# A transformer step on one Trainium2 core: the two score maps of each differential-attention head issued block by block in turn

## The chip, the cores and the metric

The kernel runs on one core of one Trainium2 chip. The metric is device time in microseconds (us), less is better. The time of the kernel before is the median of three runs.

## The reference

Two layers of a decoder are computed for a prompt of 1040 tokens and for 8 sample sequences of 4 tokens each. The change touches one place in the second layer: the differential attention of the prompt. Its core in the reference is this:

```
kc2 = kc.reshape(kc.shape[:3] + (2, DC))                       # DC = 64
s = jnp.einsum('bqhcd,bshcd->bhcqs', qc, kc2).astype(f32) * DC ** -0.5
p = jax.nn.softmax(jnp.where(mask, s, -jnp.inf), axis=-1)
a = p[:, :, 0] - lam * p[:, :, 1]
oc = jnp.einsum('bhqs,bshe->bqhe', a.astype(vc.dtype), vc)
```

Each of the 4 heads has two score maps, c = 0 and c = 1. Each map is a product over only 64 channels, has its own softmax, and the two are then subtracted. The other 4 heads of the layer are indexer-selected attention with 128 channels: per query, the 256 best positions are found by a search over the bits of a score. The sample group does the same against 2048 cached positions, which are read page by page.

## The kernel before

The whole layer step is a row of stages, each an own block of instructions for all engines, so that each stage begins where the last one ends. The stage `attention` (L1717) holds everything named above. Its work is laid out by hand in steps. Query tiles of 128 rows are taken in the order `tiles` = 0, 1, 8, 7, 6, 5, 4, 3, 2, and a tile attends to the positions up to its own end: `width(m)` is 128, 256, 1040, 1024, 896, 768, 640, 512 and 384. Steps 0 to 35 are (tile, head) for the four differential heads, the steps after them those of the selected attention. Steps are called "heads" below: head 12 is the first head of the tile that is 1024 wide.

Scores go to PSUM, to `ps_s`, which is four banks: two regions of 1024 columns (two banks each). Every piece of score work is a unit with a number n and uses region n % 2; a unit over 1024 columns takes both. Before a unit may write, `region_free(n)` waits until unit n - 2 has been read out (`consumed`), and also n - 1 where one of the two is wide. A differential head is two units, one a map. Between heads stand units of the sample group: `sidx`, `ssum` and `part`, which use the same regions.

Within a step the engines do this:

- TensorE: the scores of head i (`head_scores`, `scores`), a small count product (L2063), the transposes of the probabilities of head i - 1 (`head_out`, L2118), sample work (L2036, L2053, L2102, L2140, L2160), and the products of head i - 1 with the values (`values`, L2128).
- VectorE: the two row maxima of head i (`maximum`, L2567), sample work (L2463, L2466), one bit of the search over all rows (`search`, L2482), and the mixing of the two maps (`mix`, L2585).
- ScalarE: the two exponentials of head i (`softmax`, L2269), the copies of the transposes (L2300), its part of the search (L2344), copies of sample scores out of PSUM (L2281, L2255), the outputs.
- SyncE and GpSimd fetch cache pages into a ring (L1959, L1962).

VectorE starts a maximum when the semaphore `s_done` has counted that unit. In `scores` a map is written in blocks of up to 512 columns: the columns below the diagonal, then the 128 diagonal columns, then a bfloat16 product with the identity (L2023) that adds the causal mask to the diagonal block. The score products use the partitions of their own map: rows 0 to 63 of the array for c = 0, rows 64 to 127 for c = 1. The mask product uses all 128 rows. A float32 product shows as two weight loads and two matmul records in the trace.

In the index units that stand ahead of step 0 the four indexer heads too have 64 channels, and unit after unit alternates between partitions 0 to 63 and 64 to 127; these have no mask product.

Of the kernel before, what the change touches and what calls it, by code (L numbers as in the profile page):

```python
# [40 lines left out]
DC = 64  # L41
# [1675 lines left out]
def attention(nc, const, a, new, q_all, kc_t, v_c, kd_t, v_d, qi_t, ki_t, w_i, neg_lam):  # L1717
# [3 lines left out]
    with ExitStack() as ctx:  # L1721
        def sb(name, shape, dt=F32):
            return ctx.enter_context(nc.sbuf_tensor(f"a_{name}", shape, dt))
# [3 lines left out]
        def sem(name):  # L1727
            used.append(sems.enter_context(nc.semaphore(f"a_{name}")))
            return used[-1]
# [7 lines left out]
        def first(m):  # L1737
            return tiles[m] * P

        def qrows(m):  # L1740
            return P if tiles[m] < NT - 1 else PTAIL

        def width(m):
            return min((tiles[m] + 1) * P, TP)

        def indexed(m):
            return width(m) > TOPK
# [14 lines left out]
        ident_b = sb("ident_b", [P, P], mybir.dt.bfloat16)  # L1762
        neg_b = sb("neg_b", [P, P], mybir.dt.bfloat16)
# [27 lines left out]
        ps_s = ctx.enter_context(nc.psum_tensor("a_pss", [P, 4 * 512], F32))  # L1791
# [3 lines left out]
        s_done, max_done, exp_done, relu_done, relu_used, picked = (  # L1795
            sem(x) for x in ("s_done", "max_done", "exp_done", "relu_done", "relu_used", "picked"))
# [28 lines left out]
        def arrived(n):  # L1825

            return 16 * sum(PER[loads[i][0]] for i in range(n % RC, n + 1, RC))
# [69 lines left out]
        def wide(n):  # L1897
            return span(n) > 1024

        def region(n):  # L1900
            return 0 if wide(n) else (n % 2) * 1024

        def head_units(m, hd):

            return [u_no[("diff", m, hd, c)] for c in range(2)] if hd < 4 else [u_no[("dsa", m, hd - 4, 0)]]
# [5 lines left out]
        for i in range(len(steps) + 1):  # L1911
            if i:
                m, hd = steps[i - 1]
                turn_list += [(m, hd, b0, min(4, nblocks(m) - b0)) for b0 in range(0, nblocks(m), 4)]
                outs.append((m, hd))
            if i in TURN_AT:
                s, q = TURN_AT[i]
# [62 lines left out]
        def _(pe):  # L1980
            def consumed(n):

                if n < 0:
                    return
                kind = units[n][0]
                if n in k_no:
                    pe.wait_ge(exp_done, k_no[n] + 1)
                elif n in r_no:
                    pe.wait_ge(relu_done, r_no[n] + 1)
                elif kind == "sidx":  # L1990
                    pe.wait_ge(srelu_done, 2 * units[n][2] + units[n][1] + 1)
                elif kind == "ssum":
                    pe.wait_ge(sc_out, units[n][1] + 1)
                else:
                    pe.wait_ge(scopied, part_no[units[n][1:3]] + 1)

            def region_free(n):
                consumed(n - 2)
                if wide(n) or (n and wide(n - 1)):
                    consumed(n - 1)  # L2000

            def scores(n):
                kind, m, h, c = units[n]
                r, w, o = qrows(m), width(m), region(n)
                q = slice(first(m), first(m) + r)
                region_free(n)
                mask = kind == "dsa" and indexed(m)
                d0 = w if mask or kind == "index" else first(m)
                cuts = [(k0, min(512, d0 - k0)) for k0 in range(0, d0, 512)] + ([(d0, w - d0)] if d0 < w else [])
                for k0, kw in cuts:  # L2010
                    out, k = ps_s[0:r, o + k0:o + k0 + kw], slice(k0, k0 + kw)
                    if kind == "dsa":
                        lhs, rhs = q_all[:, 4 + h, q], kd_t[:, k]
                    elif kind == "diff":
                        lhs, rhs = q_all[c * DC:(c + 1) * DC, h, q], kc_t[c * DC:(c + 1) * DC, h, k]
                    else:
                        p = slice((h % 2) * 64, (h % 2) * 64 + 64)
                        lhs, rhs = qi_t[p, h // 2, q], ki_t[p, k]
                    diag = k0 == d0
                    mm = pe.matmul(out, lhs, rhs, start=True, stop=not (mask or diag))  # L2020
                    if mask or diag:
                        bias = mask_sb[m][0:r, k] if mask else neg_b[0:r, 0:kw]
                        mm = pe.matmul(out, ident_b[0:r, 0:r], bias, start=False, stop=True)  # L2023
                mm.then_inc(s_done, 1)

            def sample_index(n):
                _, g, c, _ = units[n]
                o = region(n)
                region_free(n)
                for j in range(4):  # L2030
                    i = at[("ik", 2 * c + g, 0, j)]
                    pe.wait_ge(slot_in[i % RC], arrived(i))
                for k0 in range(0, 1024, 512):
                    for j in range(4):
                        i = at[("ik", 2 * c + g, 0, j)]
                        mm = pe.matmul(ps_s[32 * j:32 * j + 32, o + k0:o + k0 + 512], qix[:, 4 * g + j, :],  # L2036
                                       ring[0:64, i % RC, k0:k0 + 512], start=True, stop=True)
                if c:
                    for j in range(4):
                        mm = pe.matmul(ps_s[32 * j:32 * j + 32, 1024:1024 + KL], qix[:, 4 * g + j, :], new["ki"][:], start=True, stop=True)  # L2040
                mm.then_inc(s_done, 1)
# [140 lines left out]
            def head_scores(m, hd):  # L2182

                if hd == 4 and indexed(m):
                    pe.wait_ge(picked, col_of[m] + 1)
                for n in head_units(m, hd):
                    scores(n)

            for i in range(len(steps) + 1):
                ahead = N_DIFF <= i < len(steps) - 1  # L2190
                if i <= N_DIFF:
                    head_scores(*steps[i])
                if 0 < i - SAMPLE_FROM <= len(BITS) + 1:
                    sample_total(i - SAMPLE_FROM - 1, out_no[steps[i - 1]])
                if i:
                    head_out(*steps[i - 1])
                if ahead and not fills(i):
                    head_scores(*steps[i + 1])
                if i in INDEX_AT:
                    for g in range(2):  # L2200
                        sample_index(u_no[("sidx", g, INDEX_AT[i], 0)])
                if i in SUM_AT:
                    sample_sum(u_no[("ssum", SUM_AT[i], 0, 0)])
                if i in VALUE_AT:
                    part_values(*VALUE_AT[i])
                if i in TURN_AT:
                    part_turn(*TURN_AT[i])
                if i in SCORE_AT:
                    part_scores(u_no[("part",) + SCORE_AT[i] + (0,)])
                if i:  # L2210
                    if i > SAMPLE_FROM:
                        pe.wait_ge(total_read, min(i - SAMPLE_FROM, len(BITS) + 1))
                    values(*steps[i - 1])
                if ahead and fills(i):
                    head_scores(*steps[i + 1])
                for m, part in OUT_AT.get(i, []):
                    outputs(m, part)
# [18 lines left out]
        def _(act):  # L2236
# [11 lines left out]
            def sample_index(n):  # L2248

                _, g, c, _ = units[n]  # L2250
                o, w = region(n), span(n)
                act.wait_ge(s_done, n + 1)
                if c:
                    act.wait_ge(s_done, u_no[("ssum", 0, 0, 0)] + 1)
                nc.scalar.activation((p_s, p_s2)[g][:, 0:w], ps_s[:, o:o + w], ACT.Relu, scale=64 ** -0.5).then_inc(srelu_done, 1)  # L2255
# [16 lines left out]
            def part_copy(n):  # L2272

                _, s, q, _ = units[n]
                half, c0, w = piece(s, q)
                act.wait_ge(s_done, n + 1)
                if s == 0:
                    act.wait_ge(s_done, u_no[("ssum", 1, 0, 0)] + 1)
                else:
                    act.wait_ge(turned, t_no[("tail", s - 1, 0)] + 1)  # L2280
                nc.scalar.activation((p_s, p_s2)[half][:, c0:c0 + w], ps_s[:, region(n):region(n) + w], ACT.Copy).then_inc(scopied, 1)  # L2281
# [678 lines left out]
```

## Time and profile before

| | |
|---|---|
| median of 3 runs | 3921.81 us (3919.21 to 3923.44) |
| span of the profiled execution | 3920.0 us |
| own time of the profiled execution | not listed; the median lies 1.8 us above the span |
| TensorE busy | 3437.7 us, 88% |
| VectorE busy | 1920.0 us, 49% |
| ScalarE busy | 1151.1 us, 29% |
| GpSimd busy | 964.0 us, 25% |

All times in the profile are counted from the start of the span. PE is TensorE's matmuls, PEld its weight loads, DVE is VectorE, ACT ScalarE, POOL GpSimd. PEclk is the share of TensorE's full clock (2.4 GHz) that was granted; 0.50 is its lower level, 1.2 GHz. The differential steps lie between 2294 and about 2739 us.

### The profile page before, as it was taken

The numbers are of one execution on the slowest core, as the hardware profiler recorded it, in microseconds if no ns is written. First come the engines' busy times: TensorE is split into PE (matmuls) and PEld (weight loads), VectorE is DVE, ScalarE is ACT, GpSimd is POOL, SyncE is SP. The second block draws the span as 40 slices with busy tenths as digits, with TensorE's granted clock in tenths as the row PEclk, the third lists the DMA queues.
The fourth block names the chain that finished last, engine by engine and source line by source line (L and its number), as shares of the span: only waits on it lengthen the run. The fifth ranks groups of instructions, "written<-read, shape, count | busy, mean of one in ns | idle before, by whom it ended". The sixth has DMA issues, their size and how long they took to land. (4 is left out here: it accounts for less than half of the span.)

```text
span 3920.0 us, 51832 instructions
## 1 busy us (share of the span) xinstructions
PE 3437.7 (88%) x18171; PEld 2812.6 (72%) x18171; DVE 1920.0 (49%) x3309; ACT 1151.1 (29%) x2082; POOL 964.0 (25%) x922
## 2 busy tenths in 40 slices
PE   4988989986889999999799767885898799999998
PEld 2766766664789999888677623553366699999786
DVE  3244451222655555354444656899224655554343
ACT  3222122222511111143322245673354311111232
POOL 0000000001433444333111231121343344443332
PEclk7988999995989999999899866896898899999999
DMA  3101101101511111255221114463434311111454
GB/s 88 33 23 33 33 24 38 39 12 52 182 50 46 43 48 43 85 159 156 95 71 47 30 45 146 136 222 112 133 98 152 113 43 48 43 43 40 141 167 137
DMA packets 156853, 318.40 MB, mean 81 GB/s; under 512 B 24757, under 2 KB 77030, under 8 KB 156666
## 3 DMA queue, kind: packets, MB, share of 16 engines
q1 hardware_dynamic: 132218, 261.22, 21.2%
q0 software_dynamic: 16384, 44.06, 3.5%
q10 hardware_dynamic: 8064, 10.77, 0.9%
q8 instruction: 100, 1.64, 0.2%
q14 instruction: 87, 0.71, 0.1%
HBM read 287.49 MB, written 28.47 MB: 81 GB/s over the span
## 5 line engine op out<-in xcount | busy, mean ns | idle before, releaser
L57 PE MATMUL f_ps<-h,up_w 128*128 128x384 f32 (+1 forms) x2112 | 689.8, 327 | 5.8 <-PEq L244 5.8
L58 PE MATMUL f_ps<-h,up_w 128*128 128x384 f32 (+1 forms) x2112 | 687.7, 326 | 0.0
L59 PE MATMUL f_ps<-h,up_w 128*128 128x384 f32 (+1 forms) x2112 | 685.9, 325 | 0.0
L57 PEld LDWEIGHTS f_ps<-h,up_w 128*128 128x128 f32 x2112 | 397.9, 188 | 6.1 <-issue 6.1
L58 PEld LDWEIGHTS f_ps<-h,up_w 128*128 128x128 f32 x2112 | 398.7, 189 | 0.0
L59 PEld LDWEIGHTS f_ps<-h,up_w 128*128 128x128 f32 x2112 | 398.2, 189 | 0.0
L1348 POOL TENSOR_TENSOR up_w<-up_w,f_one 128x1024 fp32r<-128x1024 f32 x84 | 201.5, 2398 | 561.5 <-PE f_ps L59 561.5
L57 PE MATMUL d_psy<-d_w,d_l 128*128 128x512 f32 x780 | 304.0, 390 | 0.0
L59 PE MATMUL d_psy<-d_w,d_l 128*128 128x512 f32 x780 | 303.5, 389 | 0.0
L58 PE MATMUL d_psy<-d_w,d_l 128*128 128x512 f32 x780 | 303.5, 389 | 0.0
L817 PE MATMUL r_psp<-h_t,r_w 128*128 128x384 f32 (+1 forms) x768 | 255.8, 493 | 30.0 <-ACT r_q L999 20.7
L821 PE MATMUL r_psp<-r_w,h_t 128*128 128x256 f32 (+1 forms) x1152 | 272.8, 390 | 0.0
L392 POOL CAST r_l<-mix_t 128x384 fp32r<-128x384 f32 (+1 forms) x24 | 15.1, 628 | 1006.8 <-issue 957.1
L817 PEld LDWEIGHTS r_psp<-h_t,r_w 128*128 128x128 f32 x768 | 153.8, 204 | 123.5 <-ACT r_q L999 21.0
L821 PEld LDWEIGHTS r_psp<-r_w,h_t 128*128 128x128 f32 (+1 forms) x1152 | 208.7, 187 | 39.5 <-issue 0.3
L1350 POOL TENSOR_TENSOR up_w<-up_w,up_w 128x1024 fp32r<-128x1024 f32 x84 | 209.3, 2491 | 6.6
L1370 ACT ACTIVATE f_gate<-f_ps 128x384 f32<-128x384 f32 x132 | 60.9, 461 | 492.7 <-PE f_ps L59 492.7
L1380 ACT ACTIVATE f_cv<-f_cv,f_cb 128x384 f32<-128x384 f32 x132 | 79.1, 599 | 394.3 <-DVE f_cv L1423 394.3
L57 PE MATMUL p_ps<-p_w,p_h 128*128 128x512 f32 (+2 forms) x432 | 166.1, 385 | 25.5 <-DVE p_h L1667 14.0
L473 DVE TENSOR_TENSOR d_w<-down_stage,d_w 128x1024 fp32r<-128x1024 f32 x66 | 96.3, 1458 | 173.4 <-ACT d_w L412 160.1
L1431 DVE TENSOR_TENSOR a_t<-f_cv,f_ps 128x384 f32 x132 | 67.7, 513 | 216.5 <-PE f_ps L59 216.5
L59 PEld LDWEIGHTS d_psy<-d_w,d_l 128*128 128x128 f32 x780 | 146.4, 188 | 30.6
(461 smaller groups left out, 6398.3 us busy)
## 6 DMA issues: line engine op xcount, KB each, us to landing
up_w<-in_w_up SPq DMA_DIRECT2D x88, 512.0 KB, 3.5
down_stage<-in_w_down SPq DMA_DIRECT2D x68, 512.0 KB, 3.7
d_w<-in_w_down SPq DMA_DIRECT2D x64, 512.0 KB, 3.7
r_w<-in_w_rec SPq DMA_DIRECT2D x16, 1024.0 KB, 5.7
a_ring<-in_pool_ck POOLq DMA_DIRECT2D x64, 256.0 KB, 4.6
a_ring<-in_pool_ck SPq DMA_DIRECT2D x64, 256.0 KB, 4.5
a_ring<-in_pool_cv SPq DMA_DIRECT2D x64, 256.0 KB, 4.5
a_ring<-in_pool_cv POOLq DMA_DIRECT2D x64, 256.0 KB, 4.7
```

The lines of the kernel that those rows point to most:

```text
L57: pe.matmul(out, lhs[0], rhs[0], start=first, stop=False)
L58: pe.matmul(out, lhs[0], rhs[1], start=False, stop=False)
L59: return pe.matmul(out, lhs[1], rhs[0], start=False, stop=last)
L392: nc.gpsimd.tensor_copy(l2[:, s % depth, 0, 0:n], act_t(k, t0, n)).then_inc(l_high, 1)
L473: nc.vector.tensor_tensor(w2[:, s % depth, 1, :], w_sb[s % 2][:], w2[:, s % depth, 0, :].bitcast(F32), ALU.subtract).then_inc(w_split, 1)
L817: mm = pe.matmul(ps_p[:, g % 2, 0:tw], w_sb[:, 0, k, (i // 3) * P:(i // 3 + 1) * P], h_t[:, k, t0:t0 + tw], start=(k == 0), stop=(k == KD ...
L821: mm = pe.matmul(ps_p[0:rows_of(m), g % 2, 0:2 * P], h_t[:, k, m * P:m * P + rows_of(m)], w_sb[:, 1, k, :], start=(k == 0), stop=(k == KD ...
L1348: nc.gpsimd.tensor_tensor(w2[:, two, 0], w_sb[:], one[:].unsqueeze(1).to_broadcast([P, KD, P]), ALU.mult).then_inc(high_done, 1)
L1350: nc.gpsimd.tensor_tensor(w2[:, two, 1], w_sb[:], w2[:, two, 0].bitcast(F32), ALU.subtract).then_inc(split_done, 1)
L1370: ins = nc.scalar.activation(gate[:, 2 + t0:2 + t0 + wp], ps[:, c, 0, 0:wp], ACT.Copy)
L1380: nc.scalar.activation(cv[:, t0:t0 + w], cv[:, t0:t0 + w], ACT.Silu, bias=cb[:, 3:4]).then_inc(silu_done, 1)
L1431: ins = nc.vector.tensor_tensor(a_t[:, bass.ds(j * T + t0, wp)], cv[:, t0:t0 + wp], ps[:, c, 1, 0:wp], ALU.mult)
```

## The change

A new function writes both maps of a head. It waits for both regions, issues each block of columns first for map 0 and then for map 1, and ends with the two mask products, which count `s_done` up one after the other. It is used for the differential heads whose tile is at most 1024 wide: 32 of the 36. The tile that is 1040 wide (heads 8 to 11) and all other units stay as they were.

```
+            def map_scores(m, h):
+
+                r, w, q = qrows(m), width(m), slice(first(m), first(m) + qrows(m))
+                both = head_units(m, h)
+                for n in both:
+                    region_free(n)
+                d0 = first(m)
+                cuts = [(k0, min(512, d0 - k0)) for k0 in range(0, d0, 512)] + [(d0, w - d0)]
+                for k0, kw in cuts:
+                    for c, n in enumerate(both):
+                        d = slice(c * DC, (c + 1) * DC)
+                        pe.matmul(ps_s[0:r, region(n) + k0:region(n) + k0 + kw], q_all[d, h, q], kc_t[d, h, k0:k0 + kw],
+                                  start=True, stop=k0 < d0)
+                for n in both:
+                    pe.matmul(ps_s[0:r, region(n) + d0:region(n) + w], ident_b[0:r, 0:r], neg_b[0:r, 0:w - d0],
+                              start=False, stop=True).then_inc(s_done, 1)
+
...
                 if hd == 4 and indexed(m):
                     pe.wait_ge(picked, col_of[m] + 1)
+                if hd < 4 and width(m) <= 1024:
+                    map_scores(m, hd)
+                    return
                 for n in head_units(m, hd):
                     scores(n)
```

## Rows read from the trace of the kernel before

**Rows 1.** Busy time, share of the span and instructions, from the page.

```profile
PE 3437.7 (88%) x18171; PEld 2812.6 (72%) x18171; DVE 1920.0 (49%) x3309; ACT 1151.1 (29%) x2082; POOL 964.0 (25%) x922
```

**Rows 2.** Windows: from:to, length, busy us of each engine, PEclk, DMA share.

```profile
2450.00:2512.00 62.00, 54.40 (x327) 36.20 (x323) 49.04 (x119) 35.64 (x70) 6.58 (x12) 0.76 0.30 102
2512.00:2666.00 154.00, 127.99 (x931) 78.82 (x923) 144.02 (x378) 112.79 (x235) 35.08 (x64) 0.91 0.65 215
```

**Rows 3.** VectorE's waits from 2294, 2383, 2448, 2600 us: total, times, longest.

```profile
DVE a_stat L2567 <- PE a_pss L2023: 63.7, 20, 24.8
...
DVE a_stat L2567 <- PE a_pss L2023: 22.6, 7, 5.2
...
DVE a_stat L2567 <- PE a_pss L2023: 9.8, 6, 2.7
...
DVE a_stat L2567 <- PE a_pss L2023: 1.0, 2, 0.6
```

**Rows 4.** Timeline, two index units of 1024 columns: start, us, engine, line, [idle before <-releaser].

```profile
2263.00 3.79 PE L2020 MATMUL a_pss<-ki_t,qi_t 64*128 64x512 f32 x8 [1.21 <-ACT a_p L2246]
2266.78 1.94 ACT L2246 ACTIVATE a_p<-a_pss 128x1024 f32<-128x1024 f32 x2 [3.93 <-PE a_pss L2020]
```

**Rows 5.** Timeline, head 13 and what follows; the last row is head 14's.

```profile
2467.88 1.99 PE L2020 MATMUL a_pss<-kc_t,q_all 64*128 64x512 f32 x6
2469.97 1.99 PE L2020 MATMUL a_pss<-kc_t,q_all 64*128 64x512 f32 x6
2470.13 1.22 DVE L2567 TENSOR_REDUCE a_stat<-a_pss 128x1 f32<-128x1024 f32 x1 [2.70 <-PE a_pss L2023]
2471.89 0.23 PE L2023 MATMUL a_pss<-a_neg_b,a_ident_b 128*128 128x128 bf16 x1
2472.15 1.22 DVE L2567 TENSOR_REDUCE a_stat<-a_pss 128x1 f32<-128x1024 f32 x1 [0.80 <-PE a_pss L2023]
...
2483.03 2.36 DVE L2567 TENSOR_REDUCE a_stat<-a_pss 128x1 f32<-128x1024 f32 x2
```

**Rows 6.** Timeline, head 15.

```profile
2491.38 3.78 PE L2020 MATMUL a_pss<-kc_t,q_all 64*128 64x512 f32 x6
...
2495.48 1.22 DVE L2567 TENSOR_REDUCE a_stat<-a_pss 128x1 f32<-128x1024 f32 x1 [2.19 <-PE a_pss L2023]
...
2499.35 1.23 DVE L2567 TENSOR_REDUCE a_stat<-a_pss 128x1 f32<-128x1024 f32 x1 [2.65 <-PE a_pss L2023]
```

**Rows 7.** Timeline, head 5 on TensorE and VectorE.

```profile
2353.39 3.64 PE L2036 MATMUL a_pss<-a_ring,new_qix 64*32 64x512 f32 x16 [17.83 <-DMA a_ring<-in_pool_ik]
2358.45 1.19 PE L2020 MATMUL a_pss<-kc_t,q_all 64*128 64x128 f32 x4 [0.54 <-ACT qi_t L2255]
...
2359.95 0.42 DVE L2567 TENSOR_REDUCE a_stat<-a_pss 128x1 f32<-128x256 f32 x1 [24.80 <-PE a_pss L2023]
2361.27 0.42 DVE L2567 TENSOR_REDUCE a_stat<-a_pss 128x1 f32<-128x256 f32 x1 [0.89 <-PE a_pss L2023]
```

**Rows 8.** Timeline, the two maxima of head 16 and of head 24.

```profile
2510.72 2.09 DVE L2567 TENSOR_REDUCE a_stat<-a_pss 128x1 f32<-128x896 f32 x2
...
2593.02 1.56 DVE L2567 TENSOR_REDUCE a_stat<-a_pss 128x1 f32<-128x640 f32 x2
```

**Rows 9.** Timeline, map 1 of head 6 on TensorE.

```profile
2368.69 0.71 PE L2020 MATMUL a_pss<-kc_t,q_all 64*128 64x128 f32 x4 [2.51 <-DVE a_sc L2466]
```

**Rows 10.** Windows by granted clock, columns as in rows 2.

```profile
2486.70:2507.10 20.40, 18.40 (x59) 13.57 (x60) 14.57 (x40) 16.71 (x30) 0.00 (x0) 0.50 0.00 1
2507.10:2595.90 88.80, 75.29 (x507) 46.15 (x509) 83.93 (x210) 62.73 (x129) 19.73 (x36) 1.00 0.60 199
2595.90:2667.60 71.70, 58.69 (x464) 36.80 (x453) 66.28 (x183) 51.79 (x110) 15.35 (x28) 0.81 0.67 224
```

**Rows 11.** Timeline, TensorE's idle stretches in steps 14 and 26.

```profile
2487.70 3.75 PE L2128 MATMUL a_pso<-v_c,a_a_t 128*128 128x128 f32 x16 [4.68 <-issue]
...
2615.30 3.21 PE L2102 MATMUL a_pss<-a_ring,new_qx 128*32 128x256 f32 x28 [2.27 <-ACT a_p L2269]
```

## The prediction

> **What bounds the kernel now.** I read the page first. TensorE is busy for 88% of the span [rows 1], so it looks as if every TensorE microsecond saved were a microsecond won. That share is an average over stages. The change touches only the differential steps, so I asked for windows over them. There the picture turns: from 2512 to 2666 us (steps 16 to 31) VectorE is busy 144.0 of 154.0 us and TensorE 128.0; from 2450 to 2512 us (steps 12 to 15) TensorE has 54.4 of 62.0 us and VectorE 49.0 [rows 2]. VectorE's search over the bits fills the steps, and TensorE matters only where VectorE has to wait for scores. So the next view is VectorE's waits: in all of 2294 to 2736 us it waited 63.7 us for TensorE's mask product, 20 times, and once 24.8 us [rows 3]. This long one is head 5, where TensorE itself had waited 17.83 us for pages of the cache [rows 7]; no order of matmuls changes it. Last I asked for the same waits in shorter windows. 22.6 us of the 63.7 lie from 2383 to 2448 us, at heads 8 to 11, which are not changed; 9.8 us at heads 12 to 15, and 1.0 us from 2600 to 2665 us [rows 3]. So 63.7 - 24.8 - 22.6 = 16.3 us are left for the 32 changed heads, most of them at heads 12, 13 and 15 [rows 5, 6]. That is the ceiling of a direct gain: 0.4% of the time.
>
> **Does the new order do what it can do?** The same kind of product already runs on two halves of the array in this trace. The two index units at 2263.00 us, one on rows 0 to 63 and one on rows 64 to 127, have 8 records of 512 columns between them and take 3.79 us; ScalarE reads both, one straight after the other, from 2266.78 us [rows 4]. One map of head 15, at the same lower clock, has 6 records that add up to 2048 record-columns and takes 3.78 us [rows 6]. So twice the columns pass in the same time: the halves run at once. Between the maps of a differential head the mask product, on all 128 rows, stands in the way; map 1 begins 2.09 us after map 0 at full clock [rows 5]. The change takes it out of the middle. The Trainium skill (TensorE: Matmul & The Clock Gate, "The mechanism") says that matmuls start and end strictly in program order. By it the second index unit, whose place in the program is behind all four records of the first, could have begun only with the last of these, and the two would have taken nearly seven records' time instead of four; the trace does not agree. By it the sum below would be 2.1 us smaller.
>
> **The change, part by part.** Instructions: none are added or removed (144 score products and 64 mask products stand in the 32 heads, before and after). No DMA moves.
>
> *TensorE's own time.* A head's two maps take as long as one did. At 1024 columns 2.09 us of TensorE fall away, in proportion less for narrow tiles. What comes on top is the second mask product behind the first: between nothing and its 0.23 us [rows 5]; I take 0.1 us, as only its streaming remains exposed.
>
> *What VectorE sees.* Before, the maximum of map 0 ran while TensorE did map 1. Now both are ready together, and the two maxima stand back to back: 2.36 us for 1024 columns [rows 5]. So the gain of a head on which VectorE waits is not 2.09 us. From the start of map 0 to the end of the second maximum:
>
> - Head 13 before: 2472.15 + 1.22 - 2467.88 = 5.49 us. After: 2470.13 - 2467.88 = 2.25, plus 0.1, plus 2.36 = 4.71. Gain 0.8 us. Head 12 has the same two spacings: 0.8 us.
> - Head 15, at half clock: 2499.35 + 1.23 - 2491.38 = 9.20 before; 4.10 + 0.15 + 2.36 = 6.6 after. Gain 2.6 us.
> - Head 5: 2361.27 + 0.42 - 2358.45 = 3.24 before; 1.50 + 0.1 + about 0.8 = 2.4 after [rows 7]. Gain 0.8 us.
> - Heads 25 and 31: their second maxima wait 1.0 us together [rows 3]. These waits go, less 0.1 us at head 31, whose first maximum had no slack. Gain 0.9 us.
>
> Heads 12 and 13 add up, because the start of the next scores hangs, over the exponential and the transposes, on the second maximum of the head before. In all other heads VectorE comes to its first maximum with both maps done, or with map 0 done and map 1 done within the maximum; there the saving is idle time of TensorE. Sum: 0.8 + 0.8 + 2.6 + 0.8 + 0.9 = 5.9 us.
>
> *The wait that is pulled forward.* Map 0 now also waits for the region of map 1, that is, for the unit ahead of it. Queued behind that wait on TensorE are the whole head, the transposes and the values. At head 3 and head 6 that unit is read by VectorE itself, just before its maxima; at head 6 map 1 waited for it until 2368.69 us, with TensorE idle for 2.51 us and map 0 long done [rows 9]. After the change VectorE releases TensorE and then wants a full pair of maps. At head 3 that costs VectorE part of a map, but the wait for cache pages at head 5 swallows it. At head 6 the pair, of 256 columns, is ready about 0.1 us after VectorE wants it: cost 0.1 us. Where ScalarE's copy is the reader (heads 24 to 31), map 0 starts later, but VectorE is still in its search when the pair ends: nothing. That cover is VectorE's search; without it each would cost up to one maximum, 0.8 us. Bounds: 0 and 2 us; I take 0.1.
>
> *The clock.* TensorE's granted clock fell to its lower level after idle stretches: behind the idle 4.68 us ahead of 2487.70 it was 0.50 until 2507.1; an idle of 2.27 us ahead of 2615.30 lies in a stretch in which it went down and up again, 0.81 on average [rows 10, 11]. In steps 16 to 23 the clock was at full for 88.8 us [rows 10]. The change adds up to 1.9 us to TensorE's idle time in each of these steps, so I expect the pattern of the steps after them, where the clock averaged 0.81 [rows 10]. TensorE's work there: 75.3 less about 13.5 us (eight heads) is 61.8 us at full clock, or 76 us at 0.81, still under 88.8. Steps 24 to 31 ran in this pattern and made VectorE wait about 1.3 us in all. I book 1.3 us as the cost; its bounds are 0 and 19 us (below).
>
> Sum: 5.9 - 0.1 - 1.3 = 4.5 us off. The steps behind, up to the end, hang on one another, so a shift is passed on. The span of 3920.0 us becomes 3915.5; the median of the runs lies 1.8 us above the span: 3917.3 us.
>
> **The rivals.**
>
> *The clock makes TensorE the bound (slower).* For: step 15, at half clock, took 15.2 us from first maximum to first maximum (2495.48 to 2510.72), while the eight steps 16 to 23, to 2593.02, take 10.3 us each [rows 6, 8]. With 2.6 us saved a half-clock step would still be 12.6 us, 2.3 more than now. If four of the eight steps fall to it: 9.2 - 5.8 = +3.4, 3925 us. If all eight do: +12.6, 3934 us. It decides for slower from six steps on. Against: narrower tiles than step 15's, and a TensorE that is full gets its clock back (full again from 2507.1 [rows 10]). Chances: 0.12 for about four steps, 0.08 for six or more.
>
> *The other way round (a larger gain).* If the shifted steps keep full clock through step 15, the 5.8 us for which VectorE is idle between 2486.7 and 2507.1 [rows 10] go, in place of 2.6: 4.5 + 3.2 = 7.7 us; and with the waits of head 2, part of the 16.3 us [rows 3], up to 11 us: 3911 to 3914 us. Against: the idle 4.68 us ahead of it come from ScalarE and VectorE, and grow. Chance 0.18.
>
> *The maps do not overlap in the new order.* Then the first maximum comes a map later. Heads 12, 13 and 15 lose 1.1 us each, heads 17, 25, 27, 29 and 31 about 0.6 each, head 5 0.3: +6.6 us, 3928 us. Rows 4 speak against it. Chance 0.07.
>
> *The records of the two maps start strictly in turn.* Then map 1 begins one record late, when map 0's second record begins. A record of 512 columns is 3.79 / 4 = 0.9 us at half clock [rows 4], 0.45 at full. Head 15 loses 0.9, heads 12 and 13 0.45 each, head 5 0.3: 5.8 - 2.1 - 1.3 = 2.4 us off, 3919.4 us. The 3.79 us of rows 4 speak against it. Chance 0.1, beside the 0.45 of my forecast. (This is the order that the skill's page states.)
>
> **How the numbers follow.** A difference of 0.2% (7.8 us) is about what a measurement of this kernel can tell from none. The forecast and the in-turn case, 0.55 together, lie within it, and so do most of the four-step clock case and the serial case, and a part of the larger gain. Faster by over 0.2%: 0.22, from the larger gain and the tail of the forecast. Slower: 0.13. Same: 0.65. The range reaches from the larger gain, 3910.5, to the serial case, 3928; about one in ten is left out at the top and less at the bottom. The likeliest case by itself spans 3913 to 3921.
>
> **What would show it.** In the trace after, a head of 1024 columns should have 12 score records in about 2.1 us at full clock, followed by two mask products; a pair of maxima back to back at heads 12, 13 and 15, with one wait ahead and none between; TensorE's busy time in 2512 to 2666 us lower by 20 to 25 us at the same clock, VectorE's the same; PEclk under 1.00 in steps 16 to 23. TensorE some 40 us less busy and the time nearly unmoved would be the whole story. It would be wrong if steps 16 to 23 grew beyond 10.6 us each, or if step 15 ran at full clock.

## The result and the profile after

| | before | after |
|---|---|---|
| median of the timed runs | 3919.47 us (3917.87 to 3923.44, 13 runs) | 3910.11 us (3906.32 to 3916.0, 13 runs) |
| ratio, 95% interval | | 0.9977 (0.997 to 0.9985) |
| span of the profiled execution | 3920.0 us | 3912.5 us (own time 3914.14) |

The change takes 9.4 us off, just over 0.2%. I had said 3917.3, with a range from 3910.5, and had given "no change" the largest chance. In the changed steps the overlap is the forecast one, and by five profiles of each kernel it is worth 4.3 us there. The rest lies in stages that the change does not touch, and why is not shown.

Of the changed kernel's page, the busy line (answers to [rows 1]; the lines of `map_scores` are L2037 for scores and L2040 for masks, VectorE's maximum is L2587):

```profile
PE 3399.2 (87%) x18160; PEld 2789.2 (71%) x18171; DVE 1918.9 (49%) x3309; ACT 1150.5 (29%) x2082; POOL 962.6 (25%) x922
```

TensorE is 38.5 us less busy, VectorE does the same, and the span fell by 7.5 us. Windows of the changed kernel over the same two stretches as [rows 2] and, in the second fence, over the same steps as [rows 10], which now lie 10.9 us earlier:

```profile
2450.00:2512.00 62.00, 43.01 (x353) 30.70 (x351) 54.03 (x130) 42.73 (x84) 7.02 (x13) 0.83 0.36 123
2512.00:2666.00 154.00, 113.94 (x888) 69.64 (x880) 141.68 (x375) 111.07 (x231) 32.78 (x60) 0.81 0.62 206
```

```profile
2475.80:2496.20 20.40, 11.41 (x60) 9.84 (x62) 17.20 (x45) 19.01 (x34) 0.00 (x0) 0.75 0.04 16
2496.20:2585.00 88.80, 70.05 (x499) 40.07 (x495) 83.62 (x209) 62.60 (x129) 18.57 (x34) 0.88 0.58 187
2585.00:2656.70 71.70, 50.88 (x456) 33.39 (x456) 64.28 (x177) 50.29 (x107) 16.40 (x30) 0.79 0.68 226
```

Two things are to be seen in the granted clock. Around head 15, where it had been 0.50 for all of 20.4 us, it is 0.75: one long spell at 1.2 GHz became short ones (in stretches of 4 us from 2478 us on it is 0.65, 0.92, 0.93, 0.50, 0.72 and 1.00). In steps 16 to 23, where it had been 1.00, it is 0.88; VectorE's busy time there is the same and in this profile it does not wait for scores. In the four later profiles of the changed kernel it waits 0.35 us at head 17.

Timeline of the changed kernel, head 13 on TensorE and VectorE, then the scores of head 15 with the idle time ahead of its values (answers to [rows 5, 6, 11]):

```profile
2460.68 2.00 PE L2037 MATMUL a_pss<-kc_t,q_all 64*128 64x512 f32 x12
2462.60 0.28 PE L2040 MATMUL a_pss<-a_neg_b,a_ident_b 128*128 128x128 bf16 x2
...
2479.61 3.46 PE L2145 MATMUL a_pso<-v_c,a_a_t 128*128 128x128 f32 x16 [5.04 <-issue]
2482.99 2.00 PE L2037 MATMUL a_pss<-kc_t,q_all 64*128 64x512 f32 x12
```

```profile
2462.92 2.36 DVE L2587 TENSOR_REDUCE a_stat<-a_pss 128x1 f32<-128x1024 f32 x2 [2.48 <-PE a_pss L2040]
```

Twelve records take 2.00 us, where six took 1.99 before. The two maxima stand back to back behind one wait. The sums of VectorE's waits for scores over all differential steps of the changed kernel (answers to the first line of [rows 3]):

```profile
DVE a_stat L2587 <- PE a_pss L2040: 36.4, 8, 24.5
DVE a_stat L2587 <- PE a_pss L2023: 22.3, 6, 5.2
```

Together 58.7 us (each wait counted at its full length), where it was 63.7: 5.0 less. The 24.5 is head 5's wait for cache pages, as before; 22.3 is heads 8 to 11, which the change leaves alone. But VectorE also waits for ScalarE's part of the search (`a_run`), once for 2.2 us. First the kernel before, then the changed one, and where the 2.2 us stand, behind the maxima of head 15:

```profile
DVE a_cells L2489 <- ACT a_run L2344: 0.7, 3, 0.3
```

```profile
DVE a_cells L2509 <- ACT a_run L2364: 3.2, 5, 2.2
```

```profile
2495.21 0.17 DVE L2509 TENSOR_TENSOR a_cells<-a_count,a_enough 128x7 int32<-128x7 f32 x1 [2.16 <-ACT a_run L2364]
```

So once the scores of head 15 come early, ScalarE is the one that VectorE waits for (1.3 us in the four later profiles, beside 1.2 us for scores). Head 5 and head 6 in the changed kernel (answers to [rows 7, 9]):

```profile
2348.53 3.64 PE L2053 MATMUL a_pss<-a_ring,new_qix 64*32 64x512 f32 x16 [18.04 <-DMA a_ring<-in_pool_ik]
...
2353.60 1.23 PE L2037 MATMUL a_pss<-kc_t,q_all 64*128 64x128 f32 x8 [0.54 <-ACT qi_t L2275]
...
2363.10 1.21 PE L2037 MATMUL a_pss<-kc_t,q_all 64*128 64x128 f32 x8 [2.43 <-DVE a_sc L2486]
```

```profile
2364.57 0.76 DVE L2587 TENSOR_REDUCE a_stat<-a_pss 128x1 f32<-128x256 f32 x2 [0.69 <-PE a_pss L2040]
```

Head 6's map 0 now waits with map 1, and VectorE waits 0.69 us for the pair (0.1 had been booked). A wait that I had not forecast stands at head 25, again first on TensorE and then on VectorE of the changed kernel. Ahead of them, the same wait for a cache page on TensorE of the kernel before, where VectorE did not have to wait for its first maximum:

```profile
2595.51 3.34 PE L2102 MATMUL a_pss<-a_ring,new_qx 128*32 128x256 f32 x32 [3.10 <-DMA a_ring<-in_pool_ck]
```

```profile
2587.19 3.64 PE L2119 MATMUL a_pss<-a_ring,new_qx 128*32 128x256 f32 x32 [3.93 <-DMA a_ring<-in_pool_ck]
...
2593.24 1.35 PE L2037 MATMUL a_pss<-kc_t,q_all 64*128 64x512 f32 x8
```

```profile
2594.84 1.56 DVE L2587 TENSOR_REDUCE a_stat<-a_pss 128x1 f32<-128x640 f32 x2 [2.90 <-PE a_pss L2040]
```

The steps run earlier, the cache page does not come earlier by as much, and TensorE idles 3.93 us for it instead of 3.10: part of the gain is given back there.

### The profile page after: what moved, and what is told of

It reads as the page before. It is cut to its first block and busy times, and to the rows that moved or that the text cites. A ratio compares the mean times of both kernels' runs of the same rounds, so it can differ in the third digit from the quotient of the medians.

```text
span 3912.5 us, 51851 instructions
## 1 busy us (share of the span) xinstructions
PE 3399.2 (87%) x18160; PEld 2789.2 (71%) x18171; DVE 1918.9 (49%) x3309; ACT 1150.5 (29%) x2082; POOL 962.6 (25%) x922
## 5 line engine op out<-in xcount | busy, mean ns | idle before, releaser
L1431 DVE TENSOR_TENSOR a_t<-f_cv,f_ps 128x384 f32 x132 | 67.8, 513 | 216.5 <-PE f_ps L59 216.5
L1420 DVE SCALAR_TENSOR_TENSOR f_cv<-f_gate,f_cb,f_cv 128x384 f32<-128x384 f32 x132 | 167.9, 1272 | 4.7
```

Of the source, the lines that this page charges most:

```text
L1420: nc.vector.scalar_tensor_tensor(out=out, in0=gate[:, t0 + 1:t0 + 1 + w], scalar=cb[:, 1:2], in1=out, op0=ALU.mult, op1=ALU.add).then_inc( ...
L1431: ins = nc.vector.tensor_tensor(a_t[:, bass.ds(j * T + t0, wp)], cv[:, t0:t0 + wp], ps[:, c, 1, 0:wp], ALU.mult)
```

## The experiments

The timed kernels below were run five rounds each, beside the kernel before. A stage's length is the distance between the first maxima of two heads in the timeline. Single runs of one kernel scatter by about 3.5 us (standard deviation; 2.0 to 5.2 from kernel to kernel), so a median of 11 runs is good to some 1.5 us.

**The same kernels again.** `alt_again` is the changed kernel, `before_again` the kernel before, both with no edit.

> The changed kernel itself, once more. The first measurement gave 9.4 us off (ratio 0.9977); my sum gave 4.5 us off. Theory A (the sum is right, the rest is chance): about 0.9985 here, 5 to 6 us off. Theory B (the gain is real and larger than the sum): 0.9977 again. The profile tells how much of a difference of two spans comes from stages that the change does not touch; in the first pair it was 5.0 of 7.5 us.

> The kernel before, unchanged, as if it were a change: the control. Ratio 1.000 with its interval around 1, and a second profile of the old order. If the old order is sensitive to the lower clock, this profile has spells of it in steps 16 to 23 and VectorE waits of 2 us or more there, which the first profile (full clock for 88.8 us) did not have. If it is not, steps 16 to 31 take 121.0 us again.

Measured: 3912.41 against 3920.75 us, ratio 0.9979 (0.997 to 0.9988), and 3920.0 against 3921.21, ratio 0.9998 (0.9989 to 1.0007). The result repeats, and the kernel before against itself gives nothing. The profiles agree about the steps: heads 0 to 35 took 435.4 and 435.0 us before, 431.7 and 430.1 after.

**No overlap: `late_done`.** The order of before, with both regions awaited ahead and both maps counted at the end (the second argument of `scores` is by how much `s_done` is counted up). It has the early waits and the late count of the change, but neither its order nor the overlap.

```
+                if hd < 4 and width(m) <= 1024:
+                    for n in head_units(m, hd):
+                        region_free(n)
+                    for c, n in enumerate(head_units(m, hd)):
+                        scores(n, 2 * c)
+                    return
```

> The order of before (map 0, its mask, map 1, its mask), but both regions are awaited ahead and both maps are counted as done only after the second: what the change would be without any overlap on TensorE. My serial rival: 1.1 us lost at each of heads 12, 13 and 15, about 0.6 each at 17, 25, 27, 29, 31 and 0.3 at head 5, 6.6 us in all: 3926 us against 3919.5, ratio 1.0017. If counting late costs nothing because VectorE is behind anyway: 1.000.

Measured: 3934.41 against 3921.21 us, ratio 1.0035 (1.0023 to 1.0046). Heads 0 to 35 took 449.1 us. Head 13 in its timeline, on TensorE and VectorE:

```profile
2469.82 1.99 PE L2020 MATMUL a_pss<-kc_t,q_all 64*128 64x512 f32 x6
2471.74 0.23 PE L2023 MATMUL a_pss<-a_neg_b,a_ident_b 128*128 128x128 bf16 x1
2471.90 1.99 PE L2020 MATMUL a_pss<-kc_t,q_all 64*128 64x512 f32 x6
```

```profile
2474.15 2.36 DVE L2574 TENSOR_REDUCE a_stat<-a_pss 128x1 f32<-128x1024 f32 x2 [4.17 <-PE a_pss L2023]
```

So showing VectorE both maps only at the end, with the early waits, costs 13 us (I had worked out 6.6 for this case). In the profiles the changed steps take 449.1 us so, 435.1 before and 430.8 with the overlap (means of five): it costs 14 and the overlap pays back 18. The change is the difference of two larger amounts.

**Only the waits: `early_wait`.** The order and the counting of before; both regions awaited ahead of map 0.

```
+                if hd < 4 and width(m) <= 1024:
+                    for n in head_units(m, hd):
+                        region_free(n)
                 for n in head_units(m, hd):
                     scores(n)
```

> The order of before, only that a head waits for both of its regions ahead of map 0. By my sum this costs 0.1 us at head 6 alone, with the other cases covered: ratio 1.000. If the wait is the dearer part of the change (up to one maximum, 0.8 us, at heads 24, 26, 28 and 30): 2 to 3 us slower.

Measured: 3916.83 against 3921.21 us, ratio 0.9991 (0.9982 to 1.0); heads 0 to 35 took 436.2 us in its profile, 1 more than before. In the profile the waits cost 1 us, within the bounds of 0 to 2 and above the 0.1 booked. Nothing in it would make the kernel faster, and yet its runs lie 3.2 us lower on the mean (with an error of about 1.3), which its steps do not show.

**Map by map: `map_by_map`.** The two loops exchanged: all blocks of map 0, all of map 1, then both masks.

```
-                for k0, kw in cuts:
-                    for c, n in enumerate(both):
+                for c, n in enumerate(both):
+                    for k0, kw in cuts:
```

> Map 0 whole, then map 1 whole, then both mask products: the mask product is out of the middle, but the blocks do not alternate. If each half of the array takes its products by itself, as the index units did, this equals the changed kernel within 1 us and a head of 1024 columns still takes about 2.1 us. If matmuls start strictly in program order, the two maps overlap by one record only and the time is that of the two maps in a row: 5 to 10 us slower than the kernel before.

Measured: 3917.47 against 3920.75 us, ratio 0.9995 (0.9986 to 1.0004). Head 12 in its timeline:

```profile
2446.90 2.96 PE L2037 MATMUL a_pss<-kc_t,q_all 64*128 64x512 f32 x12
```

Twelve records take 2.96 us, 0.96 more than block by block. In the single records of the trace, map 1's first, seventh in the program, starts at 2447.868, together with map 0's third (map 0's first: 2446.900). In the changed kernel the records of a pair start 0.007 us apart. So TensorE starts a record on the other half of the rows before its turn, but here only four places ahead. It is so at all twelve heads with three blocks a map (12 to 23); at the twelve with two blocks (24 to 35), where map 1's first record is the fifth, it starts about 0.013 us after map 0's first. A float32 product is two records, so these runs can't tell four records from two products. The three-block tiles need the alternation; in two-block units, as the index units of [rows 4], four places are enough. Heads 12 to 15 took 52.7 us, where they took 54.8 before and 49.3 to 50.0 after, and heads 0 to 35 took 435.2, no less than before. So neither of the two expected cases came: it is not equal to the changed kernel, and not slower than before. The Trainium skill (TensorE: Matmul & The Clock Gate, "The mechanism") has matmuls start strictly in program order; this trace does not agree.

**One part of the tiles.** Each has the new order for some widths only, by the condition alone:

```
all_but_256_1024:   hd < 4 and width(m) <= 1024 and width(m) not in (256, 1024)
only_256_1024:      hd < 4 and width(m) in (256, 1024)
only_1024:          hd < 4 and width(m) == 1024
only_128_256:       hd < 4 and width(m) in (128, 256)
only_896_768:       hd < 4 and width(m) in (896, 768)
only_640_512_384:   hd < 4 and width(m) in (640, 512, 384)
```

> The complement: the pair order for the tiles of 128, 896, 768, 640, 512 and 384 columns. By my sum: 0.9 us gained at heads 25 and 31, 1.3 us lost to the clock: no change. If the larger measured gain sits here, 4 us off or more. If the clock cost is larger than I took it, up to 5 us slower.

> The pair order only for the tiles of 256 and 1024 columns (heads 4 to 7 and 12 to 15); the rest as before. My sum puts 0.8 + 0.8 + 2.6 + 0.8 - 0.1 = 4.9 us of the gain here, and no clock cost: 3914.6 us against 3919.5, 1.3 us better than my sum for the whole change. If the gain comes from the narrower tiles too, it is clearly less than that of the whole change (under 4 us against 9).

> The pair order only for the tile of 1024 columns (heads 12 to 15). The traces so far put steps 12 to 15 at 54.8 us in the old order and 49.3 to 50.0 in the new one: 5 us off in those four steps, ratio 0.9987. If the whole gain of 8.6 us sits here, 0.9978.

> The pair order only for the tiles of 128 and 256 columns (heads 0 to 7), most of which stand ahead of TensorE's wait for cache pages. Theory: that wait swallows what changes before it, and heads 5 to 7 give 0.2 us: ratio 1.000. If the 3 us that the sum does not explain come from here: 0.9992.

> The pair order only for the tiles of 896 and 768 columns (heads 16 to 23), which ran without a wait in the profile of the kernel before. My sum: nothing gained, up to 1.3 us lost to the clock. The new theory (these heads have no slack left, and whenever the lower clock falls on them the old order makes VectorE wait about 2.5 us, the pair order does not): 1 to 4 us off, no wait of VectorE at heads 16 to 23 in the profile, and PEclk under 1 there.

> The pair order only for the tiles of 640, 512 and 384 columns (heads 24 to 35), where the sum has 0.9 us. If the 3 us that the sum does not explain come from here: 0.9992 and a stretch from head 24 to head 32 that is 2 us or more under the 80.3 us of the kernel before; otherwise 0.9998.

| new order for | median | before | ratio (95%) | heads 12 to 15 | 16 to 19 | heads 0 to 34 |
|---|---|---|---|---|---|---|
| all but 256, 1024 | 3915.91 | 3920.75 | 0.9994 (0.9984 to 1.0004) | 54.8 | 41.7 | 438.4 |
| 256, 1024 | 3913.84 | 3920.75 | 0.9988 (0.998 to 0.9997) | 49.3 | 44.4 | 435.2 |
| 1024 | 3917.32 | 3920.69 | 0.9993 (0.9984 to 1.0002) | 49.2 | 44.4 | 435.3 |
| 128, 256 | 3919.13 | 3920.69 | 0.9992 (0.9983 to 1.0001) | 54.8 | 41.7 | 434.7 |
| 896, 768 | 3919.95 | 3921.21 | 1.0001 (0.9992 to 1.001) | 54.8 | 43.2 | 438.4 |
| 640, 512, 384 | 3914.08 | 3920.69 | 0.9987 (0.9978 to 0.9996) | 54.9 | 41.7 | 435.0 |

The last three columns are from one profile each, in us, and one profile need not stand for a kernel's runs: that of `only_256_1024` is of its slowest run (3922.86 us against the median of 3913.84). The heads of 1024 columns alone give the whole 5.5 us of heads 12 to 15. But then they lose 2.7 again in heads 16 to 19, and 2.8 in heads 24 to 31 (83.2 us against 80.4), where head 25 waits 2.52 us for its scores. Of `only_1024`, the windows around head 19, and head 19's maxima:

```profile
2500.00:2527.00 27.00, 23.18 (x157) 14.51 (x157) 25.61 (x63) 18.13 (x38) 5.46 (x10) 1.00 0.50 170
2527.30:2541.00 13.70, 13.70 (x46) 7.14 (x45) 10.58 (x26) 10.73 (x20) 1.09 (x2) 0.50 0.34 120
```

```profile
2531.95 1.09 DVE L2587 TENSOR_REDUCE a_stat<-a_pss 128x1 f32<-128x896 f32 x1 [0.24 <-PE a_pss L2023]
2535.39 1.09 DVE L2587 TENSOR_REDUCE a_stat<-a_pss 128x1 f32<-128x896 f32 x1 [2.35 <-PE a_pss L2023]
```

With the old order a stretch at 1.2 GHz fills TensorE (13.70 of 13.70 us) and VectorE waits. In the changed kernel TensorE's pairs are half as long and a slow stretch stays hidden: 41.7 to 42.1 us. The new order of 896 and 768 columns gains nothing by itself (the steps took 3.3 us more, 438.4, in both profiles that have it without that of 1024), but beside that of 1024 it keeps what was won. The whole-kernel ratios can't be added up: `only_640_512_384` gains 6.6 us by its medians, while its heads 24 to 31 took 79.2 us, 1.2 less than before, and all its steps 435.0, the same as before. That led to the next runs.

**Where is the rest? Three more profiled executions of each kernel**, no edit (`before_p3` to `p5`, `after_p3` to `p5`).

> The kernel before, unchanged, for one more profiled execution. From head 0 to head 35 I expect 435.0 to 435.5 us again, whichever theory holds. Ahead of head 0 anything from 2289 to 2297 us.

> The changed kernel, unchanged, for one more profiled execution. If the changed steps are worth what the profiles showed so far, head 0 to head 35 takes 430 to 432 us (3.5 to 5.1 less than before), and the rest of the timed difference is scatter of untouched stages. If the changed steps are worth more than that in most executions, some of the new ones show 427 us or less.

> The kernel before once more. If the untouched stages only scatter, its time ahead of head 0 falls anywhere between 2289 and 2297 us, as those of the changed kernel do; if they hang on the change in some way, it lies above the changed kernel's each time.

> The changed kernel once more. Head 0 to head 35 430 to 432 us by my theory, 427 us or less by the rival. Ahead of head 0 2289 to 2297 us if that stage only scatters.

> The kernel before once more, as the fifth profiled execution. Head 0 to head 35 435.0 to 435.5 us; ahead of head 0 between 2289 and 2297 us.

> The changed kernel once more, as the fifth profiled execution. Head 0 to head 35 430 to 432 us if the changed steps are worth 3.5 to 5 us, 427 us or less if they are worth more in some executions.

Measured: 3923.58, 3921.22 and 3921.84 us before, 3911.99, 3908.26 and 3913.77 after. With the two profiles that each kernel had already there are five of each; means in us, with the lowest and the highest:

| stage | before | after | difference |
|---|---|---|---|
| start to head 0 (untouched) | 2294.5 (2290.7 to 2296.8) | 2291.5 (2288.4 to 2294.9) | -3.0 |
| heads 0 to 34 (changed) | 435.1 (434.9 to 435.4) | 430.8 (430.1 to 431.7) | -4.3 |
| head 35 to the end of attention | 237.0 (234.9 to 238.4) | 235.4 (233.4 to 236.5) | -1.6 |
| from there to the end | 952.5 (951.7 to 953.7) | 952.9 (951.7 to 953.6) | +0.4 |
| span | 3919.2 (3914.4 to 3921.9) | 3910.7 (3906.6 to 3912.5) | -8.5 |

The five spans show the timed difference, and half of it is not in the steps that the change touches. The changed steps hardly scatter; the others do. Nearly all of the first row's difference arises in the index units, from about 2257 us on. They stand ahead of the first changed instruction. The second full-height pair of them and the rest, first of `before_p4`, then of `after_p4`:

```profile
2262.87 4.69 PE L2020 MATMUL a_pss<-ki_t,qi_t 64*128 64x512 f32 x8 [1.07 <-ACT a_p L2246]
2267.77 24.83 PE L2020 MATMUL a_pss<-ki_t,qi_t 64*128 64x512 f32 x64 [0.20 <-ACT a_p L2246]
```

```profile
2262.04 2.90 PE L2020 MATMUL a_pss<-ki_t,qi_t 64*128 64x512 f32 x8 [1.07 <-ACT a_p L2266]
2265.14 21.69 PE L2020 MATMUL a_pss<-ki_t,qi_t 64*128 64x512 f32 x64 [0.20 <-ACT a_p L2266]
```

The windows of the two over 2265 to 2272 us, in the same order:

```profile
2265.00:2272.00 7.00, 6.80 (x14) 2.20 (x11) 2.98 (x4) 2.78 (x3) 3.10 (x6) 0.50 0.19 56
```

```profile
2265.00:2272.00 7.00, 6.71 (x21) 3.08 (x22) 5.93 (x7) 4.67 (x6) 3.10 (x6) 1.00 0.17 52
```

The same 64 records take 3.1 us less where the full clock is back earlier. Against the first profile of before, the stretch from 2235 us to head 0 was 3.2 us longer in three of the five profiles of before and in none of the changed kernel's, where it was 1.7 us shorter in three. In the other ten kernels' profiles it came out in all three ways. From the start of the first full-height index unit to the end of the last, all twenty profiles show one of three lengths, 29.65, about 31.3 or about 34.6 us. Nine of the profiles have the new order at head 0, right behind; five of them show the shortest and one the longest. Of the eleven with the old order there, one shows the shortest and six the longest. That leans towards the order moving the odds, but it is no proof, and nothing here shows by what path (the first row's difference has a standard error of 1.5 us). The timed runs, 24 of the changed kernel, lie 8.6 us below on the mean, with an error of about 1, so something beyond the 4.3 us is there; its cause is open. It is not special to the whole change: `early_wait` and `only_640_512_384` too were faster on the mean, by 3.2 and 5.2 us, with steps of 436.2 and 435.0 us.

**A better version: `wide_below`.** Beside head 5's wait for cache pages, the largest waits left are at heads 8 to 11, where map 1 waits for map 0 to be read, since each takes all of `ps_s`. They have only 16 rows, so map 1 can lie in partitions 32 to 47 of the same columns. The changed kernel with this:

```
+        def below(n):
+            return 32 if units[n][0] == "diff" and units[n][3] == 1 and wide(n) else 0
...
-                if wide(n) or (n and wide(n - 1)):
+                if (wide(n) or (n and wide(n - 1))) and not below(n):
...
-                    out, k = ps_s[0:r, o + k0:o + k0 + kw], slice(k0, k0 + kw)
+                    out, k = ps_s[y:y + r, o + k0:o + k0 + kw], slice(k0, k0 + kw)
```

The maximum and the exponential read `ps_s[y:y + r, ...]` with y = below(n) too.

> A version that goes further: the changed kernel, and at heads 8 to 11 (1040 columns, 16 rows) map 1 is written to partitions 32 to 47 of the same columns, so that it need not wait until map 0 has been read. VectorE waits 5.15 us for map 1 at each of these heads in the old form; the second map can then follow the first on TensorE and its maximum comes about 2 us after the first instead of 6.4. If TensorE's and ScalarE's loop does not take the time back: 2 to 4 us a head, 8 to 16 us under the changed kernel, 3896 to 3904 us. If it does (the next scores hang on the transposes, not on VectorE): under 4 us.

Measured: 3892.72 against 3920.69 us, ratio 0.9933 (0.9919 to 0.9946), the fastest kernel here. Head 8 in its timeline:

```profile
2383.70 1.23 DVE L2593 TENSOR_REDUCE a_stat<-a_pss 16x1 f32<-16x1040 f32 x1
2387.13 1.23 DVE L2593 TENSOR_REDUCE a_stat<-a_pss 16x1 f32<-16x1040 f32 x1 [2.20 <-PE a_pss L2027]
```

The wait ahead of the second maximum falls from 5.16 to 2.20 us here and to 0.7 at heads 9 to 11, and heads 8 to 11 from 68.6 us (mean after) to 54.8: 13.8 us for four heads, three times what the change under study brings to 32. The median lies below the 3896 to 3904 us expected, 17 to 20 us under the changed kernel. The profile, of the slowest of its five runs (3900.83 us), has 14.6 of them in the steps (416.2 against 430.8); where the rest lies is not shown.

## Why the prediction was right or wrong

**What bounds the steps: right.** 38.5 us of TensorE's work went (40 forecast), and 4.3 us of the changed steps' time. In 2512 to 2666 us it fell by 14.0 instead of 20 to 25; I had given that for the same clock, and it was 0.81 instead of 0.91.

**The halves overlap: right.** Both maps in 2.00 us; the in-turn rival (0.45 us late per pair) and the serial rival fell. The serial rival's price, 6.6 us, was half of what `late_done` measured.

**Heads 12, 13 and 15: right in kind, 1.0 us too small.** Forecast 4.2 us; by the means of five profiles heads 12 to 15 went from 54.6 to 49.4, 5.2 off. The 1.0 is at heads 12 and 13: steps 12 and 13 gave 2.6 us where 1.6 was booked. The second maxima's waits of 0.8 went as forecast, and in four of the five profiles head 13's first maximum waited 1.5 us instead of 2.7, for which I had no term. At head 15, steps 14 and 15 gave the 2.6 us forecast, but by another path. I had kept it at half clock. In the profile shown its pair took 2.00 us, and from the start of its scores to the end of the second maximum 4.6 us passed (9.2 before, 6.6 forecast): a gain of 4.6 us, of which the wait for ScalarE's search behind it took 2.2 back. That is also why the "larger gain" rival did not come, though the clock rose from 0.50 to 0.75: I had priced it at all of VectorE's 5.8 idle us and had looked at TensorE's waits alone.

**Head 5, less the wait pulled forward: too large.** Forecast 0.7 us off; heads 0 to 7 took 91.4 before and 91.3 after. Head 3's and head 6's waits of 0.9 to 1.2 and 0.7 us, where 0.5 and 0 had been, took back what head 5 gave.

**Heads 25 and 31: wrong.** Forecast 0.9 us off; heads 24 to 31 took 80.9 us in both. Their second maxima no longer wait, but head 25's first now waits 1.1 to 2.9 us, ahead of which TensorE waits for a page of the cache. I had taken that no transfer would be met earlier. The kernel before does this too where its steps come early: in `before_p3`, 2.5 to 3 us ahead of the other four at head 24, head 25 waits 2.52 us and heads 24 to 31 take 83.3.

**The clock: direction right, price too high.** In steps 16 to 23 it fell to 0.88 and 0.93 (0.81 expected), and the steps took 0.3 us more in place of 1.3 (head 17's wait of 0.35 us in four profiles). These steps stayed at 10.3 us each, so the rival in which TensorE becomes the bound fell. `only_1024` shows what a slow stretch costs there without the short pairs: 2.7 us.

**Heads 8 to 11: not in the sum.** Untouched, yet 0.7 us longer by the means (67.8 to 68.6), within their scatter (66.1 to 69.0).

Sum: 5.2 + 0.1 + 0.0 - 0.3 - 0.7 = 4.3 us off, against 4.5 forecast. That the total agrees is luck: misses of 1.0 us at heads 12 and 13 and 1.0 at the clock, one way, cancel against 0.6 at heads 0 to 7, 0.9 at heads 25 and 31 and 0.7 at heads 8 to 11, the other.

**The step that failed is the last one**, from the changed steps to the whole time: "The steps behind, up to the end, hang on one another, so a shift is passed on." With it every other stage was put at no difference, without a reason, and the base was the median of three runs. Of the 7.2 us between 3917.3 and 3910.1, 2.3 are the base (3921.81 in three runs, 3919.47 in thirteen). The other 4.9 are the timed 9.4 less my 4.5. The profiles have 4.2 us of such a difference in stages that the change does not touch: 3.0 ahead of the first changed instruction, where nothing can be passed on, and 1.6 behind head 35, less 0.4 in the rest. What made them shorter stays open. My range was made of mechanisms of the changed steps alone. It had no term for the stages around them, though those ahead of head 0 alone scatter by 6 us in five profiles of one kernel.

## What to carry to other kernels

Here two float32 products on 64 rows each, alternated block by block, took what one takes; one map after the other, the overlap started only four matmul records ahead of its turn. A saving on an engine with slack is worth only the waits that another engine has for it. When pricing such a wait, ask which engine comes next: at head 15 it was ScalarE, and it kept 2.2 us. Look at the largest waits first: those that a change of layout could remove stood in four heads that this change left alone. Where a change is worth less than the scatter of the untouched stages, take that scatter from several executions before giving a range, and compare the changed stages by themselves.

## What the runs showed of the hardware

In these runs a record on the other half of the rows started four places ahead of its turn and no more (2447.868, with the third's 2447.862; the first's is 2446.900). Around head 15 TensorE was busy for 11.4 of 20.4 us where it had been for 18.4, the idle stretch ahead of it was longer (5.04 against 4.68 us), and its granted clock was 0.75 where it had been 0.50; I had expected it to stay low, and what brought it back is not shown. And identical instructions ahead of the change took 21.69 or 24.83 us; in 2265 to 2272 us, at their start, the granted clock was 1.00 in the first case and 0.50 in the second.
